# Ten weight slots in one turning ring instead of eight and two used once, with SyncE's and TensorE's expert programs written out pair by pair

## The chip, the cores and the metric

One core of a Trainium2 chip (trn2) runs the whole program; seven cores are idle. The metric is the device time of one execution in microseconds, as the median of several runs. All arithmetic is float32.

## The reference, cut to what matters

A one-layer decoder step over 288 tokens (256 of a prompt, 32 of samples): RWKV-7 mixing and a convolution module, cross-attention over a memory, and a mixture of experts. The change concerns the last part alone:

```python
for e in range(N_EXPERTS):                                   # 32
    gate = jnp.minimum(t @ w_gate[e] + b_gate[e], SWIGLU_LIMIT)
    up = jnp.clip(t @ w_up[e] + b_up[e], -SWIGLU_LIMIT, SWIGLU_LIMIT)
    hid = (up + 1.0) * gate * jax.nn.sigmoid(gate * SWIGLU_ALPHA)
    y = y + comb[:, e:e + 1] * (hid @ w_down[e] + b_down[e])
```

Each of `w_gate[e]`, `w_up[e]`, `w_down[e]` is 1024 x 1024 in float32, 4 MB; 32 experts have 403 MB of such weights, and each is read once. The final norm multiplies the sum by the row `g_final`.

## The kernel before, in words

**Stages.** The first stage (mixing, attention, routing) takes until about 385 us. The experts follow in 16 pairs. Of each expert up to 64 of the tokens that chose it are gathered; if one has more, further rounds follow in a loop that the data of these runs never enters.

**One pair on TensorE** (`step`, line 1294). Six products of a 4 MB matrix each, in this order: n = 0 gate of the first expert, n = 1 its up, n = 2 and 3 gate and up of the second expert, n = 4 and 5 the down matrices of both. `product` (line 1197) writes each as 32 matmuls on line 1214, in two halves of 2 MB (c = 0 and 1). Between them stand the scatter of the pair before (line 1279 for the sample tokens, 1291 for the two prompt tiles), the biases (line 1228), transposes (lines 1234 and 1336), and the dispatch, which gathers the tokens of the pair to come (lines 1242 and 1246).

**The slots.** A slot holds half a matrix, 2 MB (128 partitions x 4096 floats). Six slots lie in `ring`, slots 6 and 7 at the start of `arena`, and two more, 8 and 9, at its end. `place_first` lays the first ten halves of pair 0 into slots 2 to 9 and 0 and 1; slots 8 and 9 are filled this once, and their place then takes `b_down` and the rows of `g_final`. From the last halves of pair 0 on, `place` turns through slots 0 to 7. Load number 12q + 2n + c of pair q, product n, half c goes to slot (12q + 2n + c) mod 8, so a pair's layout repeats every two pairs, which the code calls `odd`.

**What sets the order.** SyncE (SP) issues every weight transfer, in the order in which TensorE will read them, on one hardware queue. `experts` (line 470) issues halves, for pairs 0, 1 and 15; `experts_whole` (line 455) issues a whole matrix of 4 MB into two neighbouring slots, for pairs 2 to 14. Ahead of each transfer SP waits until TensorE has read what lay in the slot (`emptied`: a semaphore `slot_free` of that slot, or `up_done` or `down_done`, with which a product tells its end). With eight slots that is what lay four matrices back. As the queue is in order, a transfer that waits holds back all behind it. TensorE in turn waits on the semaphore `slot_in` of a slot ahead of a product.

**Loops.** SP's pairs 2 to 13 are a loop of six iterations of two pairs. TensorE's pairs 0 to 3, 14 and 15 are written out and pairs 4 to 13 are a loop of five iterations of two pairs (`rounds`). DVE and ACT loop over pairs 2 to 13, two pairs in an iteration.

**The small rows.** `small` loads `b_gate` and `b_up` in pair 0. `small_later` (line 449) loads `b_down` (128 KB) and `g_final` (a 4 KB row, spread to 128 partitions, 512 KB, and four of 32 KB) in pair 1, ahead of that pair's n = 2. The products with `b_down` (lines 1283 and 1293) are done in the scatters of pair 2.

Of the kernel before, what the change touches and what calls it, by code (L numbers as in the profile page):

```python
# [22 lines left out]
P = 128  # L23
D = 1024
KT = D // P
# [12 lines left out]
SLOTS = 8  # L38
WHOLE = 1
# [29 lines left out]
FIRST_SLOT = 2  # L69
ONCE = 2  # L70
# [9 lines left out]
def place(odd, n, c):  # L80

    load = 12 * odd + 2 * n + c
    return load % SLOTS, load // SLOTS


def place_first(n, c):

    load = 2 * n + c
    if load < SLOTS - FIRST_SLOT:
        return FIRST_SLOT + load, 0  # L90
    if load < SLOTS:
        return load + ONCE, 0
    return place(0, n, c)


def frees(n, c):

    return c == 0 or n in (0, 2)


def halves_left_out(i):

    per_pair = [sum(place(odd, n, 0)[0] == i for n in range(6)) for odd in range(2)]
    return (PAIRS // 2 - 1 - WHOLE) * sum(per_pair) + per_pair[0]


OPENED = SLOTS - ONCE
LATER_FILLS = [f - (i < FIRST_SLOT) for i, f in enumerate(FRONT_FILLS)]
FREED = [sum(frees(n, c) for odd in range(2) for n in range(6) for c in range(2) if place(odd, n, c)[0] == i)
         for i in range(SLOTS)]  # L110

UNFREED = [sum(frees(n, c) for n in range(4) for c in range(2) if place(0, n, c)[0] == i) for i in range(SLOTS)]


def emptied(odd, n, c):

    n_was, back = (n - 4) % 6, n < 4
    i, _ = place(odd, n, c)
    if frees(n_was, c):
        loads = [(o, m) for o in range(2) for m in range(6) if place(o, m, c)[0] == i]  # L120
        at = 6 * odd + n - 4
        return "slot_free", sum(frees(m, c) for o, m in loads if 6 * o + m <= at) - UNFREED[i]
    done = "up_done" if n_was in (1, 3) else "down_done"
    return done, (-2 if back else 0) + 1 + (n_was in (3, 5))
# [31 lines left out]
def build(nc, A, O):  # L156
    with ExitStack() as ctx:
# [18 lines left out]
        SPARE = 27096 - ONCE * SLOT  # L176
# [8 lines left out]
        def weights(i):  # L185

            if i < RING:
                return ring[:, i * SLOT:(i + 1) * SLOT]
            at = (i - RING) * SLOT if i < SLOTS else SPARE + (i - SLOTS) * SLOT
            return arena[:, at:at + SLOT]  # L190

        def whole_slot(i):

            return ring[:, (i - 1) * SLOT:(i + 1) * SLOT] if i < RING else arena[:, 0:2 * SLOT]
# [57 lines left out]
        gf_tail = arena[:, SPARE + D:SPARE + D + 256]  # L252
# [6 lines left out]
        combT = arena[0:NE, 18240:18528]  # L259
# [72 lines left out]
        def QB(n):  # L332
# [20 lines left out]
            opened pick_ready disp_done xe_ready one_ready gate_done g_ready sig_ready up_done wpickT_done gT_ready hid_ready hT_done hT_ready  # L353
# [3 lines left out]
        spare_in = [S["mem_in"], S["router_in"]]  # L357
        slot_free = {i: sem(f"slot_free{i}") for i in range(SLOTS) if FREED[i]}
# [25 lines left out]
        def _(sp):  # L384
# [54 lines left out]
            LAST_ROWS = (("const_in", "shift_ld", "lora_in"), ("piece0", "piece1", "piece2"))  # L439
# [8 lines left out]
            def small_later():  # L448
                sp.wait_ge(S["up_done"], 2)
                sp.dma_start(b_down, A["b_down"]).then_inc(S["ext_ld"], 16)  # L450
# [4 lines left out]
            def experts_whole(q, s, u, odd):  # L455
                for n, (w, p) in enumerate(MATRICES):
                    i, _ = place(odd, n, 1)
                    done, val = emptied(odd, n, 1)
                    if done == "slot_free":
                        sp.wait_ge(slot_free[i], u * FREED[i] + val)  # L460
                    else:
                        sp.wait_ge(S[done], 2 * s + val)
                    src = w[bass.ds(2 * q + p, 1), :, :].rearrange("a p f -> p (a f)")
                    sp.dma_start(whole_slot(i), src).then_inc(slot_in[i], 16)

            def experts(q, s, u, odd, first=False, second=False, last=False):
                for n, (w, p) in enumerate(MATRICES):
                    if second and n == 2:
                        small_later()
                    for c in range(2):  # L470
                        i, fill = place_first(n, c) if first else place(odd, n, c)
                        if first and n < 5:
                            if i < SLOTS:
                                sem_, val = last_front[i]
                                sp.wait_ge(S[sem_], val)
                        elif second and n < 2:
                            sp.wait_ge(*((S["up_done"], 1) if (n, c) == (0, 1) else (S["opened"], 9 + n + c)))
                        elif not first:
                            done, val = emptied(odd, n, c)
                            if done == "slot_free":  # L480
                                sp.wait_ge(slot_free[i], u * FREED[i] + val)
                            else:
                                sp.wait_ge(S[done], 2 * s + val)
                        if first and i == RING:
                            small()
                        src = w[bass.ds(2 * q + p, 1), :, c * SLOT:(c + 1) * SLOT].rearrange("a p f -> p (a f)")
# [3 lines left out]
                        elif first and n == 5:  # L490
                            for k in range(4):
                                sp.wait_ge(S["opened"], 4 * c + k + 1)
                                sp.dma_start(weights(i)[:, k * D:(k + 1) * D], src[:, k * D:(k + 1) * D]).then_inc(S["x_in"] if k < 3 else slot_in[i], 16)
                        elif i >= SLOTS:
                            sp.dma_start(weights(i), src).then_inc(spare_in[i - SLOTS], 16)
# [21 lines left out]
            with sp.Fori(1, ROUNDS) as r:  # L517
                with sp.If(n > r * CAP):
                    with sp.Fori(0, PAIRS // 2 - 1) as t:
                        for odd in range(2):  # L520
                            experts(2 * t + odd, r * PAIRS + (2 * t + odd), r * (PAIRS // 2) + t, odd)
                    experts(PAIRS - 2, r * PAIRS + PAIRS - 2, r * (PAIRS // 2) + (PAIRS // 2 - 1), 0)
                    experts(PAIRS - 1, r * PAIRS + PAIRS - 1, r * (PAIRS // 2) + (PAIRS // 2 - 1), 1, last=True)
# [8 lines left out]
        def rounds(eng, step, closing, next_round=None, whole=None):  # L532

            step(0, 0, 0, 0, 0, first=True)
            step(0, 1, 1, 0, 1)
            later = whole or step
            if not whole:
                with eng.Fori(1, PAIRS // 2 - 1) as t:
                    for odd in range(2):
                        step(0, 2 * t + odd, 2 * t + odd, t, odd)  # L540
            else:
                for odd in range(2):
                    whole(0, 2 * WHOLE + odd, 2 * WHOLE + odd, WHOLE, odd)
                with eng.Fori(WHOLE + 1, PAIRS // 2 - 1) as t:
                    for odd in range(2):
                        whole(0, 2 * t + odd, 2 * t + odd, t, odd)
            later(0, PAIRS - 2, PAIRS - 2, PAIRS // 2 - 1, 0)
            step(0, PAIRS - 1, PAIRS - 1, PAIRS // 2 - 1, 1, last=True)
# [3 lines left out]
            with eng.Fori(1, ROUNDS) as r:  # L552
                with eng.If(n > r * CAP):
                    if next_round:
                        next_round(r)
                    u = r * (PAIRS // 2)
                    step(r, 0, r * PAIRS, u, 0, first=True)
                    step(r, 1, r * PAIRS + 1, u, 1)
                    with eng.Fori(1, PAIRS // 2 - 1) as t:
                        for odd in range(2):  # L560
                            step(r, 2 * t + odd, r * PAIRS + (2 * t + odd), r * (PAIRS // 2) + t, odd)
                    step(r, PAIRS - 2, r * PAIRS + PAIRS - 2, u + (PAIRS // 2 - 1), 0)
# [1684 lines left out]
```

## Time and profile before

| | us |
|---|---|
| median of 3 runs (lowest to highest) | 1308.28 (1306.85 to 1309.69) |
| profiled execution, its own time | 1309.02 |
| its span, first to last instruction | 1307.2 |
| TensorE matmul busy in the span | 1271.3 (97%) |
| TensorE idle for weights of the down matrices | 16.6 in 8 waits |
| SyncE's queue waiting for TensorE, whole-matrix transfers | 707.0 in 78 waits |
| rate of transfers, whole span | 355 GB/s |
| rate in the last two thirds | 427 to 433 GB/s |

A share of busy time over the span mixes the stage ahead of the experts, where DMA is little used, with the experts, where both TensorE and DMA are busy nearly all the time. So the stretches have to be looked at one by one: in each, whether TensorE waits for weights or SyncE waits for slots. SyncE's waits cost nothing by themselves; they do where the DMA queue runs empty.

### The profile page before, as it was taken

What the parts mean: (1) busy time and instruction counts of PE and PEld (TensorE: products, weight loads), DVE (VectorE), ACT (ScalarE), POOL (GpSimd) and SP (SyncE); (2) the same over time, 40 slices, a digit from 0 to 9 for tenths busy, and PEclk for the clock granted to TensorE, in tenths of its full rate; (3) what the DMA queues carried; (4) which work ended last, traced back from release to release, by engine and by line L of the source; (5) the groups of instructions that cost most, each with busy time, mean ns of one, the idle gap of its engine ahead of it and who ended that gap; (6) DMA issues with size and microseconds to landing.
All of it is one profiled execution on the core that took longest, in us unless ns stands there. A gap on an engine that the chain in (4) does not pass through costs nothing.

```text
span 1307.2 us, 18662 instructions
## 1 busy us (share of the span) xinstructions
PE 1271.3 (97%) x8160; PEld 626.8 (48%) x8160; DVE 412.6 (32%) x836; ACT 192.4 (15%) x353; POOL 11.7 (1%) x31
## 2 busy tenths in 40 slices
PE   9999999999999999999999999999999999999996
PEld 7778866677773443434334343433433343443332
DVE  4987746433122122222221212122121212122122
ACT  4114323222121010100101000010100000010002
POOL 0000000000000000000000000000000000000000
PEclk9999999999989999999999999999999999999998
DMA  9333041495999999999999999999999999999995
GB/s 320 129 112 135 4 161 56 172 380 227 399 403 383 394 412 419 417 431 431 433 427 433 428 430 433 433 433 433 432 428 433 433 430 432 430 431 432 427 427 207
DMA packets 30317, 464.38 MB, mean 355 GB/s; under 512 B 7328, under 2 KB 8864, under 8 KB 12464
## 3 DMA queue, kind: packets, MB, share of 16 engines
q1 hardware_dynamic: 29600, 459.53, 84.2%
q0 software_dynamic: 656, 3.96, 0.7%
q8 instruction: 48, 0.79, 0.2%
q14 instruction: 13, 0.11, 0.0%
HBM read 458.34 MB, written 5.14 MB: 355 GB/s over the span
## 4 chain that ended last, share of the span: by engine, by line
PE 77%; DMA 19%; DVE 2%; ACT 1%; issue 0%; SPq 0%; DVEq 0%
PE ps L1214 39%; PE ps L636 25%; DMA ring<-in_w_down 19%; PE ps L1246 5%; PE ps L1291 2%; PE ps L1242 1%; PE ps L1228 1%; PE ps L1234 1%; DVE ring L1624 0%; DMA ring<-in_w_in 0%; PE ps L1336 0%; PE ps L1279 0%; PE ps L1293 0%; DVE arena L1627 0%; PE ps L1181 0%
## 5 line engine op out<-in xcount | busy, mean ns | idle before, releaser
L1214 PE MATMUL ps<-ring,xT 128*64 128x512 f32 x1504 | 335.7, 596 | 0.6 <-DMA ring<-in_w_gate 0.6
L636 PE MATMUL ps<-arena,ring 128*128 128x288 f32 (+3 forms) x1136 | 225.6, 367 | 1.3 <-DMA ring<-in_w_in 1.2
L1214 PEld LDWEIGHTS ps<-ring,xT 128*64 128x64 f32 x1504 | 104.2, 137 | 215.2 <-issue 211.8
L636 PEld LDWEIGHTS ps<-arena,ring 128*128 128x128 f32 (+1 forms) x1136 | 176.9, 177 | 47.5 <-issue 4.7
L1214 PE MATMUL ps<-ring,arena 128*64 128x512 f32 x768 | 178.3, 611 | 16.6 <-DMA ring<-in_w_down 16.6
L1379 ACT ACTIVATE arena<-ps 128x512 f32<-128x512 f32 (+5 forms) x136 | 76.4, 570 | 635.8 <-PE ps L1234 367.0
L1214 PE MATMUL ps<-arena,xT 128*64 128x512 f32 x544 | 120.7, 596 | 0.3
L1214 PEld LDWEIGHTS ps<-ring,arena 128*64 128x64 f32 x768 | 54.6, 140 | 121.3 <-issue 109.6
L2087 DVE TENSOR_TENSOR arena<-arena,ps 128x512 f32<-128x512 f32 x64 | 44.0, 687 | 130.2 <-PE ps L1291 117.3
L1214 PEld LDWEIGHTS ps<-arena,xT 128*64 128x64 f32 x544 | 37.6, 137 | 81.5 <-issue 77.7
L2039 DVE TENSOR_TENSOR xT<-ps,vec 128x1024 f32<-128x1024 f32 x15 | 18.4, 1225 | 177.0 <-PE ps L1246 177.0
L1246 PE MATMUL ps<-arena 128*128 128x128 f32 x512 | 63.8, 285 | 0.0
L1291 PE MATMUL ps<-arena 128*128 128x512 f32 x128 | 63.8, 619 | 0.0
L1246 PEld LDWEIGHTS ps<-arena 128*128 128x128 f32 x512 | 60.7, 198 | 2.0 <-issue 0.2
L2097 DVE TENSOR_SCALAR xT<-ps 128x512 f32<-128x512 f32 x32 | 22.1, 691 | 121.8 <-PE ps L1228 121.8
L636 PE MATMUL ps<-ring,arena 128*32 128x256 f32 (+4 forms) x456 | 59.1, 382 | 0.8 <-ACT arena L1379 0.8
L1214 PE MATMUL ps<-arena 128*64 128x512 f32 x256 | 56.6, 595 | 0.0
L1573 ACT ACTIVATE xT<-xT 128x512 f32<-128x512 f32 x32 | 20.1, 629 | 237.0 <-DVE xT L2097 237.0
L1627 DVE SCALAR_TENSOR_TENSOR arena<-arena,vec 128x256 f32<-128x256 f32 x128 | 51.4, 473 | 2.5 <-ACT arena L1392 2.5
L2102 DVE TENSOR_SCALAR xT<-ps 128x512 f32<-128x512 f32 x32 | 22.0, 688 | 81.5 <-PE ps L1214 81.5
L2127 DVE COPY arena<-ps 64x512 f32<-64x512 f32 x16 | 10.9, 682 | 99.3 <-PE ps L1214 99.3
L1291 PEld LDWEIGHTS ps<-arena 128*128 128x128 f32 x128 | 21.6, 189 | 35.1 <-issue 35.1
(227 smaller groups left out, 765.6 us busy)
## 6 DMA issues: line engine op xcount, KB each, us to landing
ring<-in_w_gate SPq DMA_DIRECT2D x26, 4096.0 KB, 28.5
ring<-in_w_down SPq DMA_DIRECT2D x20, 4096.0 KB, 29.9
ring<-in_w_up SPq DMA_DIRECT2D x13, 4096.0 KB, 27.1
arena<-in_w_up SPq DMA_DIRECT2D x13, 4096.0 KB, 28.7
arena<-in_w_down SPq DMA_DIRECT2D x6, 4096.0 KB, 29.1
ring<-in_w_gate SPq DMA_DIRECT2D x10, 2048.0 KB, 16.8
ring<-in_w_up SPq DMA_DIRECT2D x6, 2048.0 KB, 24.0
arena<-in_w_up SPq DMA_DIRECT2D x6, 2048.0 KB, 31.2
```

Of the source, the lines that this page charges most:

```text
L636: return nc.tensor.matmul(out, lhsT, rhs, start=start, stop=stop)
L1214: last = nc.tensor.matmul(out[AT[h ^ swap], :], lhs(k), part(weights(i), 0, 4, D)[:, k % 4, h * 512:(h + 1) * 512], start=(fresh and k == ...
L1228: last = nc.tensor.matmul(out[AT[h], :], one_e[o, p, :], b[:, h * 512:(h + 1) * 512], start=(out is psU), stop=(out is psG), skip_group_ch ...
L1246: last = nc.tensor.matmul(to[:, k * P:(k + 1) * P], h_tok[:, j, k * P:(k + 1) * P], pick[:, j, :, :], start=False, stop=(j == 1), skip_gro ...
L1291: last = nc.tensor.matmul(out, gT[:, h, j * P:(j + 1) * P], ye[h], start=True, stop=not biased, skip_group_check=True)
L1379: return a.activation(out, in_, ACT.Copy, scale=scale)
L1573: nc.scalar.activation(sig, gmin, ACT.Sigmoid, scale=1.702).then_inc(S["sig_ready"], 1)
L1627: return v.scalar_tensor_tensor(out, x, s, y, o0, o1)
L2039: nc.vector.tensor_tensor(xe.rearrange("p k a c -> p k (a c)"), psX.rearrange("p (k t) -> p k t", k=KT), g_moe.unsqueeze(2).broadcast_to([ ...
L2087: nc.vector.tensor_tensor(y[:, j, at], y[:, j, at], (psY, psX)[j][:, at], ALU.add).then_inc(S["y_added"], 1)
L2097: nc.vector.tensor_scalar(gmin, psG, 7.0, None, ALU.min).then_inc(S["g_ready"], 1)
L2102: link(nc.vector.tensor_scalar(ug, psU, 7.0, -7.0, ALU.min, ALU.max))
```

## The change

`SLOTS` is 10, and all ten turn: load number l of all 192 goes to slot `TURN[l % 10]`, where `TURN` begins at slot 2. SP waits ahead of a load for the load ten before it, five matrices back. The first ten loads lie where they lay. The `slot_free` semaphores become one, `used`, which TensorE raises in the order of its products. `experts` now has both forms of transfer; pairs 2 to 14 are whole as before. SP's loop and TensorE's loop go: all 16 pairs are written out, also in the rounds that never run. DVE and ACT loop one pair at a time. As slots 8 and 9 are no longer free later, `b_down` moves to partitions 64 to 95 beside `b_gate` and `b_up` and is loaded with them; `combT`, its partner, moves to the same partitions; the rows of `g_final` are loaded after the last weights, into slot 4, and DVE's `closing` waits for them. The `b_down` products move from pair 2 to pair 6.

```diff
-SLOTS = 8
-WHOLE = 1
+SLOTS = 10
+TURN = (2, 3, 4, 5, 6, 7, 8, 9, 0, 1)
+WHOLE = range(2, PAIRS - 1)
+BIASED = 6
...
-def place(odd, n, c):
-    load = 12 * odd + 2 * n + c
-    return load % SLOTS, load // SLOTS
...
+def load_of(q, n, c):
+    return 12 * q + 2 * n + c
+def slot_of(load):
+    return TURN[load % SLOTS]
...
-        gf_row = arena[:, SPARE:SPARE + D]
+        gf_row = ring[:, 4 * SLOT:4 * SLOT + D]
...
-        b_down = arena[0:NE, SPARE + D + 256:SPARE + 2 * D + 256]
+        b_down = arena[2 * NE:3 * NE, 13056:14080]
...
             def small():
-                for dst, name in ((b_gate, "b_gate"), (b_up, "b_up")):
+                for dst, name in ((b_gate, "b_gate"), (b_up, "b_up"), (b_down, "b_down")):
...
+            def final_rows(r):
+                sp.wait_ge(S["used"], r * (USED * PAIRS) + used_up_to(load_of(PAIRS - 1, 1, 0)))
                 sp.dma_start(gf_row, A["g_final_row"].broadcast_to([P, D])).then_inc(S["ext_ld"], 16)
...
+            def wait_used(r, load):
+                q, n, c = load // 12, load % 12 // 2, load % 2
+                if frees(n, c):
+                    sp.wait_ge(S["used"], r * (USED * PAIRS) + used_up_to(load))
+                else:
+                    sp.wait_ge(S["up_done" if n in (1, 3) else "down_done"], r * (2 * PAIRS) + (2 * q + 1 + (n in (3, 5))))
...
+                    if q in WHOLE:
+                        load = load_of(q, n, 1)
+                        i = slot_of(load)
+                        wait_used(r, load - SLOTS)
+                        sp.dma_start(whole_slot(i), w[e, :, :]).then_inc(slot_in[i], 16)
+                        continue
...
-            experts(0, 0, 0, 0, first=True)
-            experts(1, 1, 0, 1, second=True)
-            with sp.Fori(WHOLE, PAIRS // 2 - 1) as t:
-                for odd in range(2):
-                    experts_whole(2 * t + odd, 2 * t + odd, t, odd)
-            experts_whole(PAIRS - 2, PAIRS - 2, PAIRS // 2 - 1, 0)
-            experts(PAIRS - 1, PAIRS - 1, PAIRS // 2 - 1, 1, last=True)
+            for q in range(PAIRS):
+                experts(0, q)
+            final_rows(0)
             results(0)
...
-            rounds(pe, step, closing, next_round, functools.partial(step, both=True))
+            for pair in range(PAIRS):
+                step(0, pair, pair)
+            closing(0)
...
             def closing(r):
+                dve.wait_ge(S["ext_ld"], r * (16 * 5) + (64 + 16 * 8))
```

The first place where the order moves is SyncE's queue from pair 1 on. The four names after "waits" are semaphores that TensorE raises: `opened` and `slot_free` when half a matrix has been read, `up_done` and `down_done` at the end of a product. A row of 128x4096 is half a matrix, one of 128x8192 a whole one. Before, from pair 1's n = 1:

```order
L497 DMA arena<-in_w_up 128x4096 [waits opened] x2
L450 DMA arena<-in_b_down 32x1024 [waits up_done]
L451 DMA arena<-in_g_final_row 128x1024
L453 DMA arena<-in_g_final_row 32x256 x4
L497 DMA ring<-in_w_gate 128x4096 [waits slot_free0]
L497 DMA ring<-in_w_gate 128x4096 [waits down_done]
L497 DMA ring<-in_w_up 128x4096 [waits slot_free2]
L497 DMA ring<-in_w_up 128x4096 [waits down_done]
L497 DMA ring<-in_w_down 128x4096 [waits slot_free4]
```

The same place in the changed kernel, where `used` stands for `opened` and `slot_free`:

```order
L487 DMA arena<-in_w_up 128x4096 [waits used] x2
L487 DMA arena<-in_w_gate 128x4096 [waits used]
L487 DMA arena<-in_w_gate 128x4096 [waits up_done]
L487 DMA ring<-in_w_up 128x4096 [waits used]
L487 DMA ring<-in_w_up 128x4096 [waits down_done]
L487 DMA ring<-in_w_down 128x4096 [waits used]
L487 DMA ring<-in_w_down 128x4096 [waits down_done]
```

The six small transfers are gone from here, and pair 1's n = 2 goes to slots 8 and 9 in `arena` and waits for the end of pair 0's n = 3 (`up_done`), no longer for that of its n = 4 (`down_done`).

The second place is the end of SyncE's queue, in the changed kernel; before, the last result stood right behind the last `w_down` row:

```order
L481 DMA ring<-in_w_down 128x1024 [waits used]
L481 DMA ring<-in_w_down 128x1024 x3
L445 DMA ring<-in_g_final_row 128x1024 [waits used]
L447 DMA ring<-in_g_final_row 32x256 x4
L495 DMA out_y<-xT 128x512 [waits out_ready] x2
```

The rows of `g_final` now come behind the last weights and ahead of the results.

## Rows read from the trace of the kernel before

**Rows 1.** The page: TensorE's busy time, and GB/s moved in 40 equal slices.

```profile
PE 1271.3 (97%) x8160; PEld 626.8 (48%) x8160; DVE 412.6 (32%) x836; ACT 192.4 (15%) x353; POOL 11.7 (1%) x31
GB/s 320 129 112 135 4 161 56 172 380 227 399 403 383 394 412 419 417 431 431 433 427 433 428 430 433 433 433 433 432 428 433 433 430 432 430 431 432 427 427 207
```

**Rows 2.** Windows of one pair each: pairs 1, 6, 7 and 8.

```profile
core 0: us, PE busy (x) PEld busy (x) DVE busy (x) ACT busy (x) POOL busy (x), PEclk, DMA share, GB/s
438.20:493.42 55.22, 55.22 (x288) 21.30 (x286) 12.41 (x23) 4.88 (x8) 0.00 (x0) 1.00 0.98 415
...
719.49:774.75 55.26, 55.26 (x289) 21.31 (x287) 12.43 (x23) 4.88 (x8) 0.00 (x0) 1.00 1.00 431
774.75:832.50 57.75, 55.45 (x289) 21.42 (x287) 12.41 (x23) 4.88 (x8) 0.00 (x0) 1.00 1.00 432
832.50:892.40 59.90, 57.20 (x288) 21.62 (x286) 12.41 (x23) 4.88 (x8) 0.00 (x0) 0.97 1.00 429
```

**Rows 3.** TensorE's waits in the span; its timeline at two of them.

```profile
PE ps L1214 <- DMA ring<-in_w_down: 16.6, 8, 2.7
...
812.97 3.65 PE L1214 MATMUL ps<-ring,arena 128*64 128x512 f32 x16 [2.30 <-DMA ring<-in_w_down]
...
871.18 5.35 PE L1214 MATMUL ps<-ring,arena 128*64 128x512 f32 x16 [2.63 <-DMA ring<-in_w_down]
```

**Rows 4.** Windows of stretches of the expert stage, columns as in rows 2.

```profile
420.00:425.00 5.00, 5.00 (x26) 1.76 (x24) 1.15 (x2) 0.60 (x1) 0.00 (x0) 1.00 0.89 252
425.00:440.00 15.00, 15.00 (x98) 7.89 (x96) 2.11 (x4) 1.77 (x3) 0.00 (x0) 1.00 0.90 352
...
465.00:480.00 15.00, 15.00 (x76) 4.90 (x74) 4.46 (x10) 1.23 (x2) 0.00 (x0) 1.00 0.92 375
...
520.00:540.00 20.00, 20.00 (x102) 7.03 (x100) 5.29 (x12) 2.48 (x4) 0.00 (x0) 1.00 0.96 396
...
540.00:780.00 240.00, 240.00 (x1260) 94.48 (x1258) 51.78 (x96) 21.30 (x35) 0.00 (x0) 1.00 1.00 431
780.00:1285.00 505.00, 487.43 (x2474) 184.98 (x2472) 107.95 (x197) 43.76 (x72) 0.00 (x0) 0.99 1.00 431
330.00:350.00 20.00, 20.00 (x117) 15.47 (x108) 2.27 (x5) 4.73 (x10) 0.56 (x5) 1.00 1.01 428
```

**Rows 5.** SyncE's queue from 400 to 540 us: its waits, and two issues on its timeline.

```profile
SPq L464 <- PE ps L1214: 74.9, 8, 13.0
SPq L497 <- PE ps L1214: 43.1, 11, 8.1
...
466.30 0.36 SPq L464 DMA_DIRECT2D ring<-in_w_gate  x1
474.19 0.34 SPq L464 DMA_DIRECT2D ring<-in_w_up  x1
```

**Rows 6.** DMA issues: the small rows, KB each and us to landing; DVE's timeline at the end.

```profile
arena<-in_g_final_row SPq DMA_DIRECT2D x1, 512.0 KB, 3.8
arena<-in_b_down SPq DMA_DIRECT2D x1, 128.0 KB, 3.7
arena<-in_g_final_row SPq DMA_DIRECT2D x4, 32.0 KB, 3.6
...
1291.77 0.68 DVE L2127 COPY arena<-ps 64x512 f32<-64x512 f32 x1 [12.26 <-PE ps L1214]
...
1297.51 0.16 DVE L2136 RECIPROCAL const<-const 128x1 f32<-128x1 f32 x1
```

**Rows 7.** DMA queues (packets, MB, share) of 545:709, then of 712:1192; windows of stretches there.

```profile
q8 instruction: 6, 0.10, 0.2%
...
q1 hardware_dynamic: 7126, 207.29, 100.3%
...
545.00:709.00 164.00, 164.00 (x845) 62.26 (x845) 37.24 (x69) 14.59 (x24) 0.00 (x0) 1.00 1.00 431
712.00:950.00 238.00, 231.78 (x1189) 88.96 (x1189) 51.60 (x96) 20.12 (x33) 0.00 (x0) 0.99 1.00 432
```

More of the change, by code:

```diff
@@ L78, in front_fill, with asked, landings, used_up_to @@
     return slot, sum(f[2] == slot for f in FRONT[:at])
-def place(odd, n, c):
-    load = 12 * odd + 2 * n + c
-    return load % SLOTS, load // SLOTS
[L86 to L93, printed above, removed]
+LOADS = 12 * PAIRS
+def load_of(q, n, c):
+    return 12 * q + 2 * n + c
+def slot_of(load):
+    return TURN[load % SLOTS]
+def asked(load):
+    return load | 1 if load // 12 in WHOLE else load
+def landings(load):
+    i = slot_of(load)
+    return len({asked(l) for l in range(load + 1) if slot_of(asked(l)) == i})
+PER_ROUND = [len({asked(l) for l in range(LOADS) if slot_of(asked(l)) == i}) for i in range(SLOTS)]
+OPENED = 6
 def frees(n, c):
     return c == 0 or n in (0, 2)
[L101 to L124, printed above, removed]
+USED = sum(frees(n, c) for n in range(6) for c in range(2))
+def used_up_to(load):
+    return OPENED + sum(frees(l % 12 // 2, l % 2) for l in range(load + 1))
 def side(l, c):
@@ L518, in _ @@
                 with sp.If(n > r * CAP):
[L519 to L523, printed above, removed]
+                    for q in range(PAIRS):
+                        experts(r, q)
+                    final_rows(r)
                     results(r)
@@ L530, in _, with rounds @@
             sp.wait_ge(S["state_sent"], 16)
[L532 to L548, printed above, removed]
+        def rounds(eng, step, closing, next_round=None):
+            step(0, 0, 0, first=True)
+            with eng.Fori(1, PAIRS - 1) as q:
+                step(0, q, q)
+            step(0, PAIRS - 1, PAIRS - 1, last=True)
             closing(0)
@@ L555, in rounds @@
                         next_round(r)
[L556 to L562, printed above, removed]
-                    step(r, PAIRS - 1, r * PAIRS + PAIRS - 1, u + (PAIRS // 2 - 1), 1, last=True)
+                    step(r, 0, r * PAIRS, first=True)
+                    with eng.Fori(1, PAIRS - 1) as q:
+                        step(r, q, r * PAIRS + q)
+                    step(r, PAIRS - 1, r * PAIRS + PAIRS - 1, last=True)
                     closing(r)
@@ L1195, in _, with product @@
             AT = (slice(0, CAP), slice(CAP, P))
[L1197 removed]
+            def product(out, lhs, r, q, n, ks, fresh, done=None, swap=False):
+                opening, pieces, whole = isinstance(r, int) and q == 0, q == PAIRS - 1 and n == 5, q in WHOLE
                 for k in ks:
[L1200 to L1201 removed]
+                    load = load_of(q, n, k // 4)
+                    i = slot_of(load)
                     if pieces and k % 4 < 3:
[L1203 to L1208 removed]
+                        pe.wait_ge(S[LAST_ROWS[k // 4][k % 4]], r * 16 + (48 if k == 2 else 32))
+                    elif whole and k == 0 or not whole and k % 4 == 0 or pieces and k % 4 == 3:
+                        come = slot_of(asked(load))
+                        pe.wait_ge(slot_in[come], r * (16 * PER_ROUND[come]) + 16 * (FRONT_FILLS[come] + landings(asked(load))))
                     if opening and n == 0 and k == 4:
@@ L1295, in scatter_tile, with step, multiply @@
                     last.then_inc(S["scat_done"], 1)
-            def step(r, q, s, u, odd, first=False, last=False, both=False):
-                def multiply(*args, **kinds):
-                    product(*args, both=both, after=last or not isinstance(r, int), opening=opening, **kinds)
+            def step(r, q, s):
+                first, last = q == 0, q == PAIRS - 1
+                def multiply(out, lhs, n, ks, fresh, done=None, swap=False):
+                    product(out, lhs, r, q, n, ks, fresh, done, swap)
                 def in_xe(p):
@@ L1307, in step @@
                 opening = isinstance(s, int) and first
+                biased = isinstance(s, int) and q == BIASED
                 half, rest = range(KT // 2), range(KT // 2, KT)
@@ L1359, in step @@
                 pe.wait_ge(S["hT_ready"], 2 * s + 2)
[L1360 removed]
+                multiply(psT, in_hT(1), 5, range(KT), True, "down_done", swap=True)
                 if last:
@@ L1369, in closing @@
                 last.then_inc(S["tail_ps"], 1)
-            rounds(pe, step, closing, next_round, functools.partial(step, both=True))
+            for pair in range(PAIRS):
+                step(0, pair, pair)
+            closing(0)
+            pe.wait_ge(S["route_ready"], 2)
+            n = pe.value_load(load_i[0:1, 0:1], min_val=0, max_val=TOK)
+            with pe.Fori(1, ROUNDS) as r:
+                with pe.If(n > r * CAP):
+                    next_round(r)
+                    for pair in range(PAIRS):
+                        step(r, pair, r * PAIRS + pair)
+                    closing(r)
         @block.scalar
@@ L1568, in _, with step @@
             copy(y_tail, psX[:, 0:256]).then_inc(S["y_added"], 1)
-            def step(r, q, s, u, odd, first=False, last=False):
+            def step(r, q, s, first=False, last=False):
                 def gated(p):
@@ L2087, in add_tile, with step @@
                     nc.vector.tensor_tensor(y[:, j, at], y[:, j, at], (psY, psX)[j][:, at], ALU.add).then_inc(S["y_added"], 1)
-            def step(r, q, s, u, odd, first=False, last=False):
+            def step(r, q, s, first=False, last=False):
                 link = Chain(dve, S["dve_m"], r * per_round + (base + q * (PICKS + LINKS)))
```

116 lines of the change are left out of this document (41 added, 75 removed).

## The prediction, made before the changed kernel ran

> **What bounds the kernel now.** The page comes first. TensorE is busy for 97% of the span, which looks like the bound; but the GB/s line shows transfers near 430 from the eighteenth slice on, and 380 to 420 in the slices from the eleventh to the seventeenth [rows 1]. Two resources are close to their limit at once, so the stage must be cut by pair. In the windows of one pair [rows 2] the reader is to see two regimes. Pairs 1 and 6 take 55.2 us and TensorE is busy in all of it: TensorE sets the pace. Pair 7 takes 57.75 us with 55.45 busy, pair 8 59.90 with 57.20 busy: TensorE now waits. The waits and the timeline say for what: a down matrix that has not landed, first at 810.7 us (2.30 us ahead of 812.97), then once in nearly every pair, 16.6 us in 8 waits [rows 3]. From one such wait's end to the next is 871.18 - 812.97 = 58.2 us, and that is the time of a pair's weights: 25.17 MB at 432 GB/s are 58.3 us. So TensorE could do a pair in 55.2 us, the transfers need 58.2, and the difference of 3.0 us a pair eats a lead that the weights had at the start. When the lead is gone, at pair 7, the transfers set the time up to the end.
>
> A stage that ends bound by transfers ends earlier only if the transfers start earlier, run faster, or lose less time on the way. The rate is flat, 431 GB/s, from 540 us to the end [rows 4]. Ahead of 540 it is not: four stretches stand at 252, 352, 375 and 396 GB/s [rows 4]. TensorE is busy in all of them, so nothing is visible on the engine; what is short there is the queue. SyncE's queue spends 74.9 us and 43.1 us of 400 to 540 waiting for TensorE to empty a slot [rows 5], and in these four stretches the transfers asked for had run out meanwhile. That lost transfer time is paid in pairs 7 to 15.
>
> **The change part by part.** *Two more slots.* Every request from pair 1's n = 2 on waits for the matrix five back in place of four back. It goes out earlier by the time TensorE gives one matrix; the nearest row of that is the step from one request to the next where SyncE waits for TensorE, 474.19 - 466.30 = 7.9 us [rows 5]. Each of the four holes must be shorter than this to close. At a full rate of 432 (rows 7, where only weights move) they are 5 x (432 - 252)/432 = 2.1 us, 15 x (432 - 352)/432 = 2.8 us, 15 x (432 - 375)/432 = 2.0 us and 20 x (432 - 396)/432 = 1.7 us [rows 4]: 8.5 us in all, each below 7.9. The sum also lies below what two slots of 2.1 MB can hold, 4.19 MB at 432, 9.7 us of lead. So I take all 8.5 as won. Bounds: nothing, if the queue runs dry again elsewhere, and 9.7, what two slots hold. What is late next is still the down matrix: the lead lasts 8.5/3.0, some three pairs longer, so the first wait moves from pair 7 to pair 10, and the transfers still set the end. TensorE's own slack allows it: it is idle for 505.0 - 487.4 = 17.6 us between 780 and 1285 us [rows 4], more than is won.
>
> *The small rows.* `b_down` and `g_final` are 128 + 512 + 4 x 32 = 768 KB [rows 6], 0.79 MB or 1.8 us of the queue, in pair 1 and so ahead of 15 pairs of weights. `b_down` goes to pair 0, beside the other bias rows: 0.13 MB at 432 GB/s, 0.3 us at most, in the ten loads that are asked for before TensorE's first product; I take nothing. The rows of `g_final` go behind the last weights. There they land 3.8 us after their issue at the earliest [rows 6]; DVE first needs them with the reciprocal at 1297.51, 5.7 us after it takes TensorE's last product at 1291.77 [rows 6], which itself needs the last weights. Hidden, with about 2 us to spare; uncovered, all of it would cost 3.8. Won: 1.8 us.
>
> *The wait of DVE for these rows* holds only the closing's own three steps; SyncE's results come behind them anyway. *The biased scatter* moves from pair 2 to pair 6 with the same matmuls, both in the stretch where TensorE sets the pace: nothing; it frees slots of pairs 3 to 6 sooner, into a queue that is already full. *SyncE written out:* it waits most of the time, so its register work never mattered. *DVE and ACT at one pair a turn:* 12.4 us and 4.9 us busy in a pair of 55 [rows 2]: nothing.
>
> *TensorE written out.* Pair 6 lies in the loop and takes 55.26 us, pair 1 is straight code and takes 55.22 [rows 2]: the loop's branch costs nothing that I can win back. What straight code does cost are its own transfers. From 545 to 709, in code that TensorE meets for the first time, the instruction queue moved 6 packets, 0.10 MB; from 712 to 1192, when the loop turns, it moved none [rows 7]. New code for those 480 us is 480/164 x 6 = 18 packets or 0.3 MB. Lower bound, spread over all engines: 0.7 us of the queue. Upper bound, all on one of the 16 DMA engines, which then holds up each matrix: 0.30 MB at 432/16 = 27 GB/s, 11 us. The rate next to such packets is 431 against 432 without [rows 7], 1/432 of 480 us, 1.1 us. I take 1.0.
>
> The Trainium skill (Runtime: NRT & Kernel Launch, Instruction fetch mechanics) says that a taken branch out of the current pages stalls for a fetch, and that streaming straight code is mostly hidden. The trace agrees with the second half (TensorE busy 164.00 of 164.00 us beside six packets [rows 7]) and not with the first for this loop (55.26 against 55.22). By the page alone the straight code would cost nothing and the sum below would be 10.3.
>
> **Sum:** 8.5 + 1.8 - 1.0 = 9.3 us. The profiled execution took 1309.0, which gives 1299.7; the median shown is 0.7 lower, 1308.3, which gives 1299.0. I state 1299.0, as a median will be measured.
>
> **The rivals.**
> *Pages of code cost more.* If the packets fall on few DMA engines, a price between 1.0 and 11 us; at the half, 5.5, the time is 1303.5, at the end 1309. For it: 0.2% of the queue time beside full use [rows 7] leaves no room to hide. Against: the rate fell by 1 GB/s in 432 only. Chance 0.14, of which 0.04 in no difference.
> *No effect.* The holes have another cause, or the queue runs dry again with ten slots, and what is won is given back: 1308. Against: SyncE waits for slots in those very stretches, and the sizes fit. Chance 0.06.
> *TensorE waits for its own code (slower).* Over pairs 4 to 13 the program now comes through a DMA system that is full, with four matrices queued where there were three. Without any wait for weights TensorE's own end would lie 17.6 us earlier, at 1290.7; 18 packets that each stall it reach 1308.3 + 2.6 from 1.1 us each on. At 3.6 us, the landing of a 32 KB transfer [rows 6], the time is 1290.7 + 18 x 3.6 = 1355. Against: the six packets between 545 and 709 left TensorE without a gap. What decides is whether a page arrives before the one ahead is used up. Chance 0.06.
> *The queue runs faster when deeper.* With four matrices waiting each DMA engine always has its next piece. Each GB/s above 432 is worth 865/432 = 2.0 us between 420 and 1285; three give 1293. Against: with eight halves asked for at once the rate was 428 [rows 4]. Chance 0.04.
> The Trainium skill (DMA: Bandwidth & Descriptors, Specifications) gives a fabric ceiling of 435 GB/s; the 431 to 432 of the trace lie just under it.
>
> **How the numbers follow.** Forecast 0.70. About 0.2% (2.6 us) can be told from no change. Faster by more: 0.70 + 0.10 of the dear pages + 0.04 = 0.84; within: 0.06 + 0.04 = 0.10; slower: 0.06. The range: with no page cost 1298.0, less the 1.4 us that single runs lie under their median, 1296.6, and a part of the faster queue, 1295.5; above, half the upper page cost, 1303.5. Left out are the dearest pages, no effect, the slower case and most of the fast queue.
>
> **What would show it.** Right: no stretch from 420 to 540 below about 425 GB/s; TensorE's first wait for weights near pair 10; its idle time to the end down from 17.6 to near 8 us; pairs then at 58.2; instruction packets through the whole stage; the rows of `g_final` landed before DVE's closing. Wrong: holes left after 420, the rate under 430 in the last pairs (pages), or gaps on TensorE put down to no transfer of weights.

## The result, and the profile after

The changed kernel takes 1305.8 us, the median of 20 runs (1303.5 to 1309.4), against 1308.1 in 20 runs of the kernel before beside them (1306.2 to 1311.4). The ratio is 0.9979, with a 95% interval of 0.9972 to 0.9986. So it is faster, by a quarter to a third of the 9.3 us that were forecast, and 1305.8 lies above the stated range. The profiled execution took 1306.09 us with a span of 1304.3 (before: 1309.02 and 1307.2), so it shows 2.9 to 3.0 us of difference.

The page of the changed kernel, its lines on TensorE, GB/s and two queues, against [rows 1]:

```profile
PE 1265.9 (97%) x8160; PEld 623.3 (48%) x8160; DVE 412.6 (32%) x836; ACT 192.3 (15%) x353; POOL 11.7 (1%) x31
GB/s 319 131 107 141 4 140 60 164 379 227 414 409 426 427 433 432 433 428 432 432 431 431 428 431 433 433 433 426 430 431 433 434 431 431 428 430 433 425 424 143
q1 hardware_dynamic: 29600, 459.53, 83.9%
q8 instruction: 66, 1.08, 0.3%
```

The slices that stood at 383 to 419 in [rows 1] (the eleventh to the seventeenth) now stand at 409 to 433. The instruction queue moved 66 packets; before, it moved 48.

The same windows as in [rows 4], with those between them:

```profile
core 0: us, PE busy (x) PEld busy (x) DVE busy (x) ACT busy (x) POOL busy (x), PEclk, DMA share, GB/s
420.00:425.00 5.00, 5.00 (x26) 1.63 (x24) 0.00 (x0) 0.63 (x2) 0.00 (x0) 1.00 1.00 423
425.00:440.00 15.00, 15.00 (x96) 7.97 (x98) 2.11 (x4) 1.75 (x3) 0.00 (x0) 1.00 1.00 426
440.00:465.00 25.00, 25.00 (x124) 8.33 (x120) 5.84 (x9) 1.88 (x3) 0.00 (x0) 1.00 1.01 431
465.00:480.00 15.00, 15.00 (x76) 4.84 (x68) 4.46 (x10) 1.23 (x2) 0.00 (x0) 1.00 1.02 438
480.00:520.00 40.00, 40.00 (x216) 16.45 (x218) 7.96 (x13) 3.66 (x6) 0.00 (x0) 1.00 1.00 428
520.00:540.00 20.00, 20.00 (x124) 9.42 (x116) 4.46 (x10) 2.41 (x4) 0.00 (x0) 1.00 1.01 432
540.00:780.00 240.00, 240.00 (x1227) 90.87 (x1225) 51.78 (x96) 20.12 (x33) 0.00 (x0) 1.00 1.00 431
780.00:1275.00 495.00, 478.61 (x2444) 182.55 (x2442) 107.95 (x197) 41.57 (x68) 0.00 (x0) 0.99 1.00 430
```

All four holes are closed (252, 352, 375 and 396 GB/s became 423, 426, 438 and 432). But in the last window TensorE is still idle for 495.0 - 478.6 = 16.4 us, where about 8 were expected.

TensorE's waits for weights in the experts, and its timeline at the first of them and at the last, against [rows 3]:

```profile
PE ps L1182 <- DMA ring<-in_w_down: 8.0, 3, 2.7
PE ps L1182 <- DMA arena<-in_w_down: 7.6, 3, 2.7
...
922.12 3.65 PE L1182 MATMUL ps<-arena 128*64 128x512 f32 x16 [2.62 <-DMA arena<-in_w_down]
...
1215.09 5.03 PE L1182 MATMUL ps<-arena 128*64 128x512 f32 x16 [2.73 <-DMA arena<-in_w_down]
```

15.6 us in 6 waits, where it was 16.6 in 8. The first wait begins at 919.5 us, in pair 9; it was at 810.7, in pair 7. So the lead did grow, by two pairs.

The instruction queue from 712 to 1192 us, where [rows 7] show none of its packets:

```profile
q8 instruction: 19, 0.31, 0.3%
```

**Where the lead went.** The page's rates do not show it. The trace's packets do: each transfer of weights ends with 16 records of 4 bytes, one from each DMA engine. The landing spread is the time from the first of these to the last. TensorE's product starts 0.6 us after the last one in every run of the table, so the slowest engine sets the time. The table takes 76 whole-matrix transfers, from pair 2's first gate to pair 14's first down matrix, of one profiled run each; times in us, of the landing at the first and the last engine. (It also has the experiments' runs, which are told below. "Packets" are those of the instruction queue from 330 to 1200 us.)

```
run               packets  first     pair 2's gate    spread  pair 14's down    spread   76 transfers, by
                           product   first   last             first    last              first/last engine
before               18    385.4     477.5   478.6     1.1    1217.8   1221.2    3.5     740.2 / 742.6
e6_late_rows         18    382.9     475.1   475.5     0.4    1215.0   1218.7    3.6     740.0 / 743.2
e8_before_early      18    382.1     474.3   475.2     0.9    1214.5   1218.2    3.7     740.2 / 743.1
e1_te_straight       36    383.9     476.1   476.7     0.6    1216.1   1222.8    6.7     740.0 / 746.1
after                36    383.8     467.2   470.0     2.8    1205.3   1214.5    9.2     738.2 / 744.5
e3_test_early        36    385.1     468.2   470.0     1.8    1206.3   1213.5    7.2     738.1 / 743.6
e7_ten_eight_str.    36    384.8     467.8   469.6     1.8    1206.1   1213.3    7.2     738.3 / 743.7
e4_ten_then_eight    23    380.8     465.8   468.1     2.3    1203.9   1209.4    5.5     738.2 / 741.4
e5_both              23    383.2     468.2   470.6     2.4    1206.4   1211.9    5.6     738.1 / 741.3
```

Read it from the first product on, as its start differs from run to run (380.8 to 385.4 us) whatever the kernel. By the first engine, pair 2's gate landed 92.1 us after the first product before, and 83.4 after the change: 8.7 won. To pair 14's down matrix another 2.0 are won (740.2 against 738.2). That is 10.7 in all, where the forecast's gains were 10.3. But the spread at that matrix went from 3.5 to 9.2: 5.7 us are lost again at the slowest engine.

The 16 landings of that down matrix, each in us behind the first:

```
before           0.0 0.0 0.0 0.1 0.2 0.2 0.4 0.4   1.6 1.9 1.9 2.0 2.0 2.0 2.7 3.5
e1_te_straight   0.0 0.1 0.2 0.2 0.3 0.3 0.3 0.4   5.0 5.5 5.5 5.6 6.4 6.5 6.7 6.7
after            0.0 0.3 0.3 0.4 0.4 0.7 1.3 1.5   6.4 6.6 6.8 8.0 8.0 8.1 8.4 9.2
```

The engines fall into two halves: eight land within 1.5 us of the first, and the other eight lag, by 1.6 to 3.5 us before and by 6.4 to 9.2 after.

**The end.** The last waits end on SyncE. Its test for later rounds, a comparison of the loop's turns with the data, before (line 518) and after (line 504):

```profile
L518 SPq COMPARE_BRANCH  x4: 50/50/55, 1304.0 to 1306.3; - x4
```

```profile
L504 SPq COMPARE_BRANCH  x4: 50/50/60, 1298.9 to 1303.3; - x4
```

From the first to the last of the four tests it takes 2.3 us before and 4.4 after. Of single instructions in the trace: the first of these tests is followed by the next instruction after 0.5 us before (1303.99 to 1304.51) and after 2.6 us now (1298.87 to 1301.48). What it jumps over now are the 16 pairs of a later round, written out; before, it was a loop of two pairs and two more pairs. An instruction packet of 8 KB starts at 1299.8 us, within the longer jump; none starts within the shorter one. The span ends 2.8 us behind that in both.

**The account** of the two profiled spans: first product 1.6 us earlier (385.4 to 383.8; one run each, not the change's, as the table shows); pair 14's down product 5.1 earlier from there (836.4 to 831.3 us after the first product); 1.4 later, because behind its last wait of 2.73 us TensorE takes 5.03 us for 16 matmuls (the timeline above) that took 3.65 before, the mean granted clock being 0.72 of 2.4 GHz in the window from 1214.5 to 1220.5 (part of it at the lower level, 1.2 GHz) and 1.00 in the same place before; 2.4 later from the start of the last matmul of a down matrix to the end (16.1 to 18.5). -1.6 - 5.1 + 1.4 + 2.4 = -2.9, and the span went from 1307.2 to 1304.3.

### The profile page after: what moved, and what is told of

It reads as the page before. It is cut to its first block, busy times and chain, and to the rows that moved or that the text cites. A ratio compares the mean times of both kernels' runs of the same rounds, so it can differ in the third digit from the quotient of the medians.

```text
span 1304.3 us, 18542 instructions
## 1 busy us (share of the span) xinstructions
PE 1265.9 (97%) x8160; PEld 623.3 (48%) x8160; DVE 412.6 (32%) x836; ACT 192.3 (15%) x353; POOL 11.7 (1%) x31
## 4 chain that ended last, share of the span: by engine, by line
PE 78%; DMA 18%; DVE 1%; ACT 1%; issue 0%; SPq 0%; DVEq 0%
PE ps L1182 39%; PE ps L605 25%; DMA ring<-in_w_down 9%; DMA arena<-in_w_down 9%; PE ps L1211 5%; PE ps L1256 3%; PE ps L1193 2%; PE ps L1207 1%; PE ps L1199 1%; PE ps L1304 1%; DVE ring L1602 0%; DMA ring<-in_w_in 0%; PE ps L1244 0%; PE ps L1258 0%; DVE arena L1605 0%
## 5 line engine op out<-in xcount | busy, mean ns | idle before, releaser
L1182 PE MATMUL ps<-ring,xT 128*64 128x512 f32 x1216 | 270.8, 595 | 0.7 <-DMA ring<-in_w_up 0.6
L1182 PE MATMUL ps<-arena,xT 128*64 128x512 f32 x832 | 185.5, 595 | 0.1
L1182 PEld LDWEIGHTS ps<-ring,xT 128*64 128x64 f32 x1216 | 83.9, 137 | 176.6 <-issue 173.2
L1182 PE MATMUL ps<-ring,arena 128*64 128x512 f32 x640 | 145.1, 601 | 8.0 <-DMA ring<-in_w_down 8.0
L1182 PEld LDWEIGHTS ps<-arena,xT 128*64 128x64 f32 x832 | 57.4, 137 | 120.3 <-issue 117.6
L1182 PE MATMUL ps<-arena 128*64 128x512 f32 x384 | 87.6, 604 | 7.6 <-DMA arena<-in_w_down 7.6
L1182 PEld LDWEIGHTS ps<-ring,arena 128*64 128x64 f32 x640 | 45.2, 138 | 92.7 <-issue 91.6
L1211 PEld LDWEIGHTS ps<-arena 128*128 128x128 f32 x512 | 59.8, 196 | 2.0 <-issue 0.2
L1182 PEld LDWEIGHTS ps<-arena 128*64 128x64 f32 x384 | 27.2, 139 | 58.6 <-issue 57.9
```

The source lines that it names most:

```text
L1182: last = nc.tensor.matmul(out[AT[h ^ swap], :], lhs(k), part(weights(i), 0, 4, D)[:, k % 4, h * 512:(h + 1) * 512], start=(fresh and k == ...
L1211: last = nc.tensor.matmul(to[:, k * P:(k + 1) * P], h_tok[:, j, k * P:(k + 1) * P], pick[:, j, :, :], start=False, stop=(j == 1), skip_gro ...
```

## The experiments

Two theories of the missing 6.5 to 7 us were put against each other. One: the packets of TensorE's written-out code fall on few of the 16 DMA engines and hold up every matrix. The other: ten slots win less than thought, or the end is paid elsewhere. Medians of the kernel before beside the experiments were 1308.15 us (e1 to e4) and 1308.47 (e5 to e8, on another chip), so across the two groups the ratios compare better than the medians.

**e1_te_straight: the kernel before, with only TensorE's loop written out.**

```diff
-                with eng.Fori(WHOLE + 1, PAIRS // 2 - 1) as t:
+                for t in range(WHOLE + 1, PAIRS // 2 - 1):
```

> The kernel before with one edit: TensorE's pairs 4 to 13 are written out in place of its loop; eight slots, SyncE's loop and all else stay. Theory 1 (pages): some 18 more instruction packets fall on few DMA engines, whose delay adds up and holds up every matrix: slower than before by 4 to 7 us, ratio 1.003 to 1.005, 18 more instruction packets in the trace, and the spread between the first and the last DMA engine's landing of one matrix grows from about 2.5 to 8 us or more. Rival (depth): the deeper queue of ten slots lets the engines drift apart, code does not matter: within 0.1% of before, spread as before.

1311.03 us, ratio 1.0016 (1.0004 to 1.0028): slower, by about 2 us (0.5 to 3.7) by the ratio and 2.9 by the medians. Its instruction queue from 712 to 1192 us, and its waits for weights in place of 16.6 us in 8:

```profile
q8 instruction: 18, 0.29, 0.2%
```

```profile
PE ps L1214 <- DMA ring<-in_w_down: 19.4, 9, 3.1
```

The first engine takes the same 740.0 us for the 76 transfers, the last 746.1 in place of 742.6: 18 packets cost 3.5 us, all of it on the lagging engines. No wait of TensorE is put down to its own code. Between the landings that begin at 711.1 and 1196.7 us, with 18 packets, the lagging eight engines go from a mean of 2.2 us behind the first to 6.0, which is 1.7 us of one engine for each packet; the other eight stay at 0.2. In the kernel before, with no packet between 712.7 and 1188.6 us, the eight go from 1.9 to 2.0. As e1 has eight slots, the lag does not need the deeper queue. So written-out code costs more than the 1.0 taken, less than the 4 to 7 expected of it here.

**e2_pool_pages: the kernel before, with code streamed by an engine that has nothing to do.** POOL runs 4608 memsets of one element from pair 4 on, so that only the fetch of their code should be added.

```diff
+            pool.wait_ge(S["up_done"], 9)
+            for n in range(PAGES * 16):
+                for c in range(16):
+                    ins = g.memset(pad[0:1, c:c + 1], 0.0)
+                tell("route_set", ins)
```

`PAGES` is 18, and `pad` is a new tile that nothing reads.

> The kernel before with 4608 tiny memsets (18 x 256) added on GpSimd, which is idle in the expert stage, from pair 4 on; they write a tile that nobody reads. TensorE keeps its loop. Theory 1 (pages): about 18 more instruction packets, fetched for another engine, cost the same: slower than before by 3 to 7 us, with the growing spread of landings. Rival (TensorE itself loses time on straight code) and rival (depth): within 0.1% of before.

1329.15 us, ratio 1.0169 (1.0148 to 1.0190): 21 us slower, three times the upper end of the expectation. Its instruction packets come on another queue than TensorE's, 49 packets where the kernel before has 13, and TensorE now waits for gates and ups too:

```profile
q14 instruction: 49, 0.40, 0.1%
```

```profile
PE ps L1221 <- DMA ring<-in_w_down: 25.9, 10, 3.9
PE ps L1221 <- DMA ring<-in_w_gate: 6.0, 4, 2.2
PE ps L1221 <- DMA arena<-in_w_up: 1.8, 2, 1.4
```

Here the spread exceeds the 9.7 us from one transfer to the next, so the landings are told apart by the semaphore that each raises. One engine alone falls back: it is 1.8 us behind the first in the landing that begins at 606 us, 8.8 at 693 and 22.5 at 811, while the other 15 stay within 2.6 us. The 36 added packets, 0.29 MB, start from 630.7 to 825.0 us. It shrinks in the next 40 us, where the rate dips (387 GB/s from 830 to 860 us); from 866 to 1206 us, with no packet, the lag stands at 15.9 us. So all of them held up one engine, and the prediction's upper bound of 11 us for 0.30 MB on one engine was too low. But the memsets ran too (169 us of POOL), and no run tells their own cost in the 21 us from that of their code. So the size is not used below.

**e3_test_early: the changed kernel, with SyncE's test ahead of the results.** SyncE reads the count and decides while it would wait for DVE, so the long jump lies beside TensorE's last work.

```diff
-            results(0)
             sp.wait_ge(S["route_ready"], 2)
             n = sp.value_load(load_i[0:1, 0:1], min_val=0, max_val=TOK)
-            with sp.Fori(1, ROUNDS) as r:
...
+            with sp.If(n > CAP):
+                results(0)
+                with sp.Fori(1, ROUNDS) as r:
...
+            with sp.If(n <= CAP):
+                results(0)
```

> The changed kernel, but SyncE loads the largest load and tests it ahead of the results instead of behind them; with more than 64 tokens on an expert it would go through results and further rounds as before, else it only sends the results. Theory 2 (end): in the changed kernel the first jump over the written-out later rounds takes 2.6 us against 0.5 us before, and SyncE's five tests come last: without them at the end the result transfers' landing ends the run, 3.5 to 4.5 us earlier than the changed kernel, ratio to before 0.994 to 0.9955. Rival (the end is set by the transfers of the results anyway): as the changed kernel, 0.998.

1301.39 us, ratio 0.9950 (0.9932 to 0.9969), 4.4 below the changed kernel. The last product to the end takes 14.4 us in place of 18.5. The two tests stand at 1274.9 and 1279.9, well ahead of the first result at 1291.58:

```profile
L502 SPq COMPARE_BRANCH  x1: 55/55/55, 1274.9 to 1274.9; - x1
...
L512 SPq COMPARE_BRANCH  x1: 40/40/40, 1279.9 to 1279.9; - x1
...
1291.58 1.02 SPq L495 DMA_DIRECT2D out_y<-xT  x2
```

The jump between them takes up to 5.0 us there and costs nothing. So in the changed kernel SyncE's test at the end was on the path. Whether it was in the kernel before, the next run asks.

**e8_before_early: the same edit in the kernel before.** The diff is that of e3 at lines 514 to 526.

> The kernel before with SyncE's test ahead of the results, as in e3. Theory 2 says that in the kernel before DVE's own jump over its later rounds (2.8 us, it loops two pairs at a time there) ends as late as SyncE's tests: no more than 1 us faster, ratio 0.999 to 1.0. Rival (SyncE's tests alone set the end of both kernels): 4 us faster, ratio 0.997.

1308.20 us, ratio 0.9990 (0.9979 to 1.0001): no difference that can be told. DVE has such tests too; here are its four in the kernel before (line 553), and then in the changed one (line 526):

```profile
L553 DVEq COMPARE_BRANCH  x4: 62/66/69, 1301.2 to 1306.0; - x4
```

```profile
L526 DVEq COMPARE_BRANCH  x4: 63/66/69, 1295.9 to 1298.4; - x4
```

Before, DVE's last test stands at 1306.0, 0.3 us ahead of SyncE's at 1306.3, so an early SyncE leaves the end where DVE puts it. In the changed kernel DVE is through at 1298.4 and SyncE at 1303.3: the early test has something to win only there. DVE's own first jump takes 2.9 us before (1301.19 to 1304.11) and 0.7 in the changed kernel (1295.86 to 1296.54), where DVE loops one pair at a time: the change took a long jump from DVE and gave one to SyncE.

**e4_ten_then_eight: ten slots up to pair 5, then eight and TensorE's loop again.** From pair 6 on, loads turn through eight slots, a layout that repeats every two pairs, so TensorE's pairs 6 to 13 are a loop of two pairs again.

```diff
-    return TURN[load % SLOTS]
+    return TURN[load % SLOTS] if load < 12 * NARROW else TURN8[(load - 12 * NARROW) % 8]
...
-            for pair in range(PAIRS):
+            for pair in range(NARROW):
+                step(0, pair, pair)
+            with pe.Fori(0, TURNS) as t:
+                for odd in range(2):
+                    step(0, NARROW + odd, t * 2 + (NARROW + odd), t)
+            for pair in range(PAIRS - 2, PAIRS):
                 step(0, pair, pair)
```

> The changed kernel with ten slots up to pair 5 only; from pair 6 on eight slots turn, so that TensorE's pairs 6 to 13 are a loop of two pairs again (SyncE stays written out; the rows of g_final go to the then free slot 8; the biased scatter is in pair 5). Theory 1: most pages go, the holes stay closed: 5 to 8 us faster than the changed kernel at the transfers, ratio to before 0.993 to 0.995, the long jump at the end still in. Rival (depth): no better than the changed kernel, 0.998. Rival (the holes were worth little): 0.998 or slower, with holes closed in the windows from 420 to 540 us.

1301.09 us, ratio 0.9947 (0.9932 to 0.9963), 4.7 below the changed kernel, a little short of the 5 to 8 expected. Its instruction queue from 712 to 1192 us, and its waits for weights:

```profile
q8 instruction: 5, 0.08, 0.1%
```

```profile
PE ps L1190 <- DMA ring<-in_w_down: 13.3, 8, 2.7
```

The spread at pair 14's down matrix is 5.5 us, not 9.2.

**e7_ten_eight_straight: e4 with only its loop written out again.**

```diff
-            with pe.Fori(0, TURNS) as t:
-                for odd in range(2):
-                    step(0, NARROW + odd, t * 2 + (NARROW + odd), t)
+            for pair in range(NARROW, PAIRS - 2):
+                step(0, pair, pair)
```

> e4 (ten slots to pair 5, eight after) with TensorE's pairs 6 to 13 written out again: only the code's form differs from e4. Theory 1 (pages): about 15 more instruction packets, the spread of landings at pair 14 from 5.5 to 7.5 us or more, 1.5 to 4 us slower than e4, 1303 to 1305. Rival (what e4 won over the changed kernel is due to the fewer matrices queued from pair 6 on): as e4, 1301.

1305.22 us, ratio 0.9975 (0.9962 to 0.9987): 4.1 above e4 by the medians, 3.7 by the ratios, and level with the changed kernel's 0.9979. So the two extra slots win nothing that can be told after pair 5, and writing out the loop alone gives back what e4 won. In the two profiles the last engine takes 2.3 us more for the 76 transfers (743.7 against 741.4), with 13 packets more; part of the 4.1 may stand in the start of the first product, 384.8 against 380.8 in these two runs.

**e6_late_rows: the kernel before, with only the rows of `g_final` moved behind the last weights.**

```diff
+            def final_rows():
                 sp.dma_start(gf_row, A["g_final_row"].broadcast_to([P, D])).then_inc(S["ext_ld"], 16)
...
+            final_rows()
             results(0)
...
+                dve.wait_ge(S["ext_ld"], 64 + 16 * 8)
```

> The kernel before with one part of the change alone: the rows of g_final are loaded behind the last weights and DVE's closing waits for them (b_down stays in pair 1). The prediction's term by itself: 0.66 MB less in the queue of pair 1, 1.5 us faster, ratio 0.9988. Rival (they stand in a hole of the queue, since the next load waits for its slot until they are through): within 0.05% of before.

1308.46 us, ratio 1.0005 (0.9992 to 1.0018): nothing won. The windows of [rows 4] in this run:

```profile
420.00:425.00 5.00, 5.00 (x37) 2.19 (x35) 0.00 (x0) 1.56 (x3) 0.00 (x0) 1.00 0.86 316
425.00:440.00 15.00, 15.00 (x88) 7.46 (x88) 2.11 (x4) 0.81 (x2) 0.00 (x0) 1.00 0.88 350
465.00:480.00 15.00, 15.00 (x82) 5.50 (x80) 4.11 (x10) 1.97 (x4) 0.00 (x0) 1.00 0.93 398
520.00:540.00 20.00, 20.00 (x104) 6.71 (x104) 4.47 (x10) 2.59 (x5) 0.00 (x0) 1.00 0.96 399
```

The holes stay. The rows had stood in a hole: the load behind them had to wait for its slot anyway. It was issued 37.0 us after the first product with the rows ahead of it (422.4 us) and 37.0 without them (419.9).

**e5_both: e4 with e3's early test.** The diffs are those two.

> The two remedies together: ten slots to pair 5 and eight from pair 6 with TensorE's loop, and SyncE's test ahead of the results. The theories of pages and of the end add up: e4 took 1301.1, the early test took 4.4 us off the changed kernel, so 1296 to 1298 us, ratio 0.991 to 0.9925. Rival (the two remedies win the same time, for instance because both only shift the code in memory): 1300 to 1301.

1298.35 us (1296.83 to 1299.81), ratio 0.9913 (0.9900 to 0.9927): the best version, 10.1 us under the kernel before beside it, and 3.0 under e3 by the medians (4.8 by the ratios), which differs from it by slots and TensorE's loop in the later pairs. Both repairs add up: from the changed kernel's 0.9979, e3's and e4's gains together give 0.9918.

## Why the prediction was wrong

**What held.** The kernel is bound by transfers, and the lead lost in the holes is paid in the later pairs: all four closed, and 10.7 us were won at the first engine (8.5 + 1.8 = 10.3 forecast). The first wait moved by two pairs and not by the three forecast; at about 950 us the spread is 7.5 us where it was 2.6. The down matrix stayed what is late next. The rows of `g_final`, last issued by 1274.1 us, were hidden: 11.0 to 11.5 us to landing, ahead of DVE's closing at 1292.17. TensorE never waits for its own code, so that rival falls, and "no effect" falls with the holes. The rate is not higher with a deeper queue (431 before, 430 to 431 after), so that one falls too.

**The step that failed is the term "TensorE written out", at 1.0 us.** Its mechanism was named (the packets of the code, on few engines, holding up each matrix), but it was sized by the rate, 431 against 432 GB/s, which is a mean over 16 engines. The slowest engine sets the landing, and a lag on it stays as long as the queue is never empty. The prediction's bounds put the packets on all 16 engines (0.7 us) or on one (11 us, a packet at 27 GB/s taking 0.6 us); they fell on eight, and a packet cost its engine 1.7 us (e1). Of the 5.7 us lost in the profile, 4.0 grew between pair 2 and pair 14, with 36 packets in place of 18 over the stage: that is what the term measures there, against 1.0. (In e3 and e7, with as many packets, the growth is 3.0 above that of the kernel before.) The other 1.7 were there at pair 2 already (spread 2.8 against 1.1). That smaller part the prediction had not thought of: in the kernel before, the holes also let the lagging engines catch up, from 2.7 us in the landing that begins at 434.2 us to 0.8 in that of 441.4, and closing the holes takes that away. At pair 2 the four runs with holes show spreads of 0.4 to 1.1, the five without 1.8 to 2.8. The rival of the dear pages, with 5.5 us and 1303.5, was the nearer case, at a chance of 0.14. The experiments give the price of the code alone, from the runs' times: 2 to 3 us for 18 packets in e1; for 13 packets 3.7 to 4.1 between e7 and e4 and 3.0 to 4.8 between e3 and e5. They all lie above 1.0, and no run parts the 1.7.

**A second step failed: "SyncE written out", at nothing.** SyncE does wait most of the time, but behind its last result nothing hides what it does. There its jump over a written-out round costs 2.6 us where it cost 0.5, and the stretch from the last product to the end is 2.4 us longer. e3 wins 4.4 by doing the test while SyncE waits.

With 10.7 - 5.7 - 2.4 and 1.4 off for TensorE's clock behind the last wait, 1.2 us are left of the profile's gain beside the 1.6 of the earlier start. The 20 runs give 2.3 to 2.8.

**A smaller one: the small rows, 1.8 us "won".** e6 shows that alone they win nothing, as they stand in a hole. The 8.5 of the holes and the 1.8 of the rows can only be right together: with the holes closed the rows would have cost their time. That is argued; no run closes the holes and leaves the rows in pair 1.

The Trainium skill (Runtime: NRT & Kernel Launch, Instruction fetch mechanics) says that a taken branch whose target lies outside the current pages forces a fetch before execution goes on. SyncE's longer jump agrees, 2.6 us against 0.5, with a packet in the longer one alone. The prediction held TensorE's loop against this rule; but no packet was moved while that loop turned [rows 7], so its branch had nothing to fetch and does not test the rule. The Trainium skill (the same section) also calls the cost of streaming code on from page to page mostly hidden. For TensorE itself the trace agrees; the transfers that share the DMA engines with the pages pay 3.5 us for 18 packets (e1).

**What stays open.** The packets' records carry no number of an engine, so which eight engines take TensorE's code, and why, stays open; that it is eight is read from the landings. The first product starts between 380.8 and 385.4 us in kernels whose first stage is all but the same. Part of that goes with TensorE's granted clock, whose mean from 365 to 385 us is 0.74 in the kernel before (385.4), 0.91 in the changed one (383.8) and 1.00 in e4 (380.8), though also in e5 (383.2). Why the clock falls there in some runs is open, as is its fall behind the last wait: 2.6 to 2.7 us of waiting are followed by it at 1215 and not at 922 us. The cost of e2's memsets was not parted from that of their code.

## What to carry to other kernels

Where a queue of large transfers is never empty, price whatever shares its DMA engines by the slowest engine and not by the mean rate: look at the time between the first and the last engine's landing of one transfer, and at whether it grows. Code written out is a transfer too, so write out what must be and keep the loop where the order repeats (here ten slots to pair 5 and eight with a loop behind). Take a branch over a large body, and the load that decides it, while the engine waits for something else, not behind the last result.

## What the runs showed of the hardware

The landing of one 4 MB matrix spread over up to 9.2 us between the DMA engines while the mean rate stayed at 430 to 431 GB/s. 18 instruction packets of TensorE's code, 0.29 MB, held up eight of the 16 engines, each packet one engine by 1.7 us, and widened the spread by 3.2 us (3.5 to 6.7, e1); the 36 of POOL's code in e2 held up one engine alone, by up to 22.5 us. A lag stays while the queue is full (15.9 us from 866 to 1206 us in e2), and stretches of empty queue bring the engines together again (2.7 to 0.8 us in the kernel before, from 434 to 441 us). And a branch on SyncE over a body that is not entered takes 0.5 us where the body is looped and 2.6 us where it is written out.
